# A two-layer decoder trunk on one core: four of VectorE's 32 row sums per layer move from the projections to the merge

## The chip, the core and the metric

The kernel runs on one core of a Trainium2 chip. Its engines run side by side and meet only at semaphores: TensorE (PE in the rows; PEld is its weight load), VectorE (DVE), ScalarE (ACT), GpSimd (POOL) and SyncE (SP). Here the last two do little but start DMA transfers. The metric is device time in microseconds (us) for one launch, lower is better.

## What is computed

Two layers, 256 tokens, 1024 features, all in float32. Each layer has a mixer part and a gated MLP, and both are modulated by vectors that come from a conditioning vector `c`:

```python
c_act = jax.nn.silu(c)
for l in range(DEPTH):
    mod = c_act @ ada_w[l] + ada_b[l]
    sh_m, sc_m, g_m, sh_f, sc_f, g_f = jnp.split(mod, 6, axis=-1)
    h = modulate(rmsnorm(x, mix_pre_g[l]), sh_m, sc_m)
    y = mixer_sublayer(h, w_in[l], ...)
    x = x + g_m[:, None, :] * rmsnorm(y, mix_post_g[l])
    h = modulate(rmsnorm(x, ffn_pre_g[l]), sh_f, sc_f)
    y = conv_glu(h, w_up, conv_w, conv_b, w_down)
    x = x + g_f[:, None, :] * rmsnorm(y, ffn_post_g[l])
```

The mixer runs a linear recurrence, a retention and a latent attention on one input projection, projects each to 1024 features, weighs each by a sigmoid gate (`gates[:, :, b] * y_b`), adds the three and multiplies by `w_out`.

## The kernel before

**Weights in blocks.** All weights of a layer come in 73 blocks of up to 1 MB, 40 of them in the mixer, numbered in the order of their use. A block goes through three steps. SP starts its transfer into one of three slots of `raw`. ACT rounds it to `w_hi` (`split_block` of ACT, line 630). DVE writes the remainder `raw - w_hi` to `w_lo` (`split_block` of DVE, line 1132). PE then makes three products per tile from the high and low halves (`mm3`, line 1744). PE waits for the block's `lo_ready`, and SP waits for the `lo_ready` of the block that had the slot before it. So DVE's place in its own program sets when PE may start a block. In the mixer, block 14 is the second gate input of the recurrence. Blocks 18 to 35 are the 12 gate products, two 128-column tiles each (`gate`), and the projections of the three branches (`wo`). Blocks 36 to 39 are `w_out`.

**The merge.** The twelve gated pieces are numbered m = 0 to 11. PE's order around each is written out: gate m, for the first eight also a piece of attention (scores, transpose, product with v), then the projection m. For the places of this text it is: gate 6, projection 6, transpose of pair 2, first half of gate 7, attention, second half of gate 7, scores of pair 3, projection 7, gate 8, transpose of pair 3, gate 9, projection 8, two gate rows, projection 9, gate 10, projection 10. DVE has a loop over m (from line 1599): at odd m below 8 `softmax_scores` (line 1546 on), then `merge(m)` (lines 1584 to 1591), then some sums (below), then low halves of the next blocks, at odd m below 8 with `probabilities` between them (lines 1561 and 1565). Gate 7 needs block 29, whose low half DVE makes at the end of m = 5. Projection 10 needs block 34, whose low half DVE makes at m = 9 after that piece's sums.

**The sums.** `c_act @ ada_w` is done on DVE by rows: the 6144 outputs of a layer are 48 tiles of 128 rows by 1024. One `ada_sum` (line 1125) multiplies a tile by the broadcast `c_act` in place and adds it up along the row into one column of `mraw`. The mixer of a layer has 32 of them. `mixer_sums` puts one behind the low half of each of the blocks 9 to 20, `merge_sums` says how many stand behind each merge. The first eight feed `gate_column(l, 0)` at m = 0.

**Their transfers.** POOL loads the tiles into `adw`, which has two buffers, with `next_tiles` (line 548): tile n is started when sum n - 2 is done, since both use buffer n % 2. POOL runs its program in order: between the tiles stand the `halves_turned` transfers, which swap halves of rotary rows and wait for DVE (`kt_t`, `qt_t`).

**The latent norms.** After block 14's low half DVE takes `reciprocal(lat_rc)` (line 1457). PE broadcasts it with two transposes (line 1917), right behind the product of block 12 (`g1`) and ahead of all its later work, so that PE's queue stands until it is there.

Of the kernel before, what the change touches and what calls it, by code (L numbers as in the profile page):

```python
# [108 lines left out]
def trunk_kernel(nc, A, consts, out):  # L109
# [85 lines left out]
    def at_slot(l, j):  # L195

        return (SLOT[j] + l) % RING

    ctx = ExitStack()
    with ctx:  # L200
# [91 lines left out]
        NT = 3 * DK  # L292
# [111 lines left out]
        def block_shape(t, l, j):  # L404

            _, k, cols = mixer_blocks[j]
            return t[:, at_slot(l, j), 0:k * cols].rearrange("p (k n) -> p k n", k=k)

        def kv_parts(t, l, j, packed):


            v = t[:, at_slot(l, j), :].bitcast(F32) if packed == "read" else t[:, at_slot(l, j), :]
            if packed:
                v = v.rearrange("p (k two h n) -> p k two h n", k=KVK, two=2, h=HEADS)
                return [v[:, :, i] for i in range(2)]
            v = v.rearrange("p (k h two n) -> p k h two n", k=KVK, two=2, h=HEADS)
            return [v[:, :, :, i] for i in range(2)]

        def uq_parts(t, l, j, packed):


            v = t[:, at_slot(l, j), 0:QK * 4 * DQK]
            if packed == "read":
                v = v.bitcast(F32)
            if packed:
                v = v.rearrange("p (k n) -> p k n", k=QK)
                nope = v[:, :, 0:2 * P].rearrange("p k (h n) -> p k h n", h=4)
                odd, even = (v[:, :, 2 * P + 64 * i:2 * P + 64 * i + 64].rearrange("p k (h n) -> p k h n", h=2) for i in range(2))
            else:
                v = v.rearrange("p (k h n) -> p k h n", k=QK, h=4)  # L430
                nope, odd, even = v[:, :, :, 0:64], v[:, :, 1:4:2, 64:DQK], v[:, :, 0:4:2, 64:DQK]
            return [nope, odd, even]
# [87 lines left out]
        @blk.gpsimd  # L520
        def _(pool):
            pool.sem_inc(lo_ready.s, RING)
            pool.sem_inc(blk_used.s, RING)
            nc.gpsimd.memset(wbd[:], 0.0).then_inc(wbd_zero, 1)


            ada_v = A["ada_rows"].rearrange("l (t p) d -> p (l t) d", p=P)
            TILES = 2 * NT * L - ADA0
            assert TILES % 2 == 0

            def load(n, slot):
                pool.dma_start(adw[:, slot, :], ada_v[:, bass.ds(n + ADA0, 1), :].rearrange("p a d -> p (a d)")).then_inc(adw_in[slot], 16)  # L532

            pool.wait_ge(ada0_red, ADA0 - len(ON_PE))
            pool.wait_ge(ada0_used, len(ON_PE))
            pool.wait_ge(wbd_zero, 1)

            def recurrence_weights(l):

                for m, name in enumerate(("lru_wa", "lru_wx")):  # L540
                    for b in range(2):
                        blockw = A[name][l].rearrange("(i b) h k -> b h i k", b=2)[b]
                        pool.dma_start(wbd[64 * b:64 * b + 64, m, :, 64 * b:64 * b + 64], blockw).then_inc(wbd_in.s, 16)

            pool.wait_ge(hi_ready.s, hi_ready.at(0, 3))
            recurrence_weights(0)

            def next_tiles(first, last):

                for n in range(first, last):  # L550
                    pool.wait_ge(ada_red.s, n - 1)
                    load(n, n % 2)

            def halves_turned(dst, src, half, landed_sig):

                for p in range(0, P, half):
                    q = p ^ half
                    pool.dma_start(dst[p:p + half], src[q:q + half]).then_inc(landed_sig.s, 16)

            def turn(l, i):  # L560

                two = slice(2 * (i % 2), 2 * (i % 2) + 2)
                pool.wait_ge(rot_t.s, rot_t.at(l, i + 1))
                if i >= 2:
                    pool.wait_ge(rope.s, rope.at(l, i - 1))
                halves_turned(lat[:, two, :], tmp[:, two, :], 32, turn_in[i % 2])

            for l in range(L):
                t = 2 * NT * l
                for i in range(4):  # L570
                    turn(l, i)
                    if l == 0 and i == 1:
                        load(0, 0)
                        load(1, 1)
                next_tiles(t + 2, t + 6)
                pool.wait_ge(kt_t.s, kt_t.at(l, 1))
                halves_turned(lat[:, 1, :], lat[:, 0, :], 16, kt_in)
                next_tiles(t + 6, t + 11)
                pool.wait_ge(qt_t.s, qt_t.at(l, 1))
                halves_turned(turned_q, rot_tmp, 16, qt_in)  # L580
                next_tiles(t + 11, t + NT)
                if l + 1 < L:
                    pool.wait_ge(lr_ev.s, lr_ev.at(l, 2))
                    recurrence_weights(l + 1)
                next_tiles(t + NT, min(t + 2 * NT + 2, TILES))
# [466 lines left out]
        def _(dve):  # L1052
# [69 lines left out]
            def ada_sum(l, n):  # L1122

                dve.wait_ge(adw_in[n % 2], (l * NT + n // 2 + 1) * 16)
                V.scalar_tensor_tensor(adw[:, n % 2, :], adw[:, n % 2, :], 1.0, cbc[:], ALU.mult, ALU.mult,  # L1125
                                       accum_out=mraw[:, n % NT:n % NT + 1]).then_inc(ada_red.s, 1)
# [7 lines left out]
            def split_block(l, j):  # L1134
                if j == J[("c", 2)]:
                    r = block_shape(raw, l, j)
                    h = w_hi[:, at_slot(l, j), :].bitcast(F32).rearrange("p (k n) -> p k n", k=DK)
                    d = w_lo[:, at_slot(l, j), :].rearrange("p (k n) -> p k n", k=DK)
                    dve.wait_ge(hi_ready.s, hi_ready.at(l, j + 1))
                    V.tensor_tensor(d[:, :, 0:P], r[:, :, 0:P], h[:, :, 0:P], ALU.subtract)  # L1140
                    V.tensor_tensor(d[:, :, P:2 * P].rearrange("p k (q n) -> p k q n", q=4),
                                    r[:, :, P:P + 32].unsqueeze(2).to_broadcast([P, DK, 4, 32]),
                                    h[:, :, P:2 * P].rearrange("p k (q n) -> p k q n", q=4),
                                    ALU.subtract).then_inc(lo_ready.s, 1)
                elif j == J[("ukv", 0)]:
                    dve.wait_ge(hi_ready.s, hi_ready.at(l, j + 1))
                    for d, r, h in zip(kv_parts(w_lo, l, j, True), kv_parts(raw, l, j, False), kv_parts(w_hi, l, j, "read")):
                        v = V.tensor_tensor(d, r, h, ALU.subtract)
                    v.then_inc(lo_ready.s, 1)
                elif j in (J[("uq", 0)], J[("uq", 1)]):  # L1150
                    dve.wait_ge(hi_ready.s, hi_ready.at(l, j + 1))
                    for d, r, h in zip(uq_parts(w_lo, l, j, True), uq_parts(raw, l, j, False), uq_parts(w_hi, l, j, "read")):
                        v = V.tensor_tensor(d, r, h, ALU.subtract)
                    v.then_inc(lo_ready.s, 1)
                elif j < NM:
                    _, k, cols = mixer_blocks[j]
                    n = k * cols
                    s = at_slot(l, j)
                    split_lo(l, j, w_lo[:, s, 0:n], raw[:, s, 0:n], w_hi[:, s, 0:n].bitcast(F32))
                else:  # L1160
                    s = at_slot(l, j)
                    split_lo(l, j, w_lo[:, s, :], raw[:, s, :], w_hi[:, s, :].bitcast(F32))
# [155 lines left out]
                V.scalar_tensor_tensor(flat2(CD, c).rearrange("p (h n) -> p h n", n=64), vsum[:, c, :].unsqueeze(2).to_broadcast([P, 8, 64]),  # L1318
                                       -1.0 / 64, heads, ALU.mult, ALU.add).then_inc(v_ev.s, 1)

            mixer_sums = {j: n for n, j in enumerate(range(9, 21))}
            merge_sums = (2, 1, 2, 2, 2, 1, 2, 1, 2, 1, 2, 2)
            assert len(mixer_sums) + sum(merge_sums) == NT + DK

            def mixer_split(l, j):
                split_block(l, j)
                if j in mixer_sums:
                    ada_sum(l, mixer_sums[j])

            for l in range(L):  # L1330
# [121 lines left out]
                ret_scores(0)  # L1452
                ret_scores(1)
                silu(0)
                split_block(l, 14)
                dve.wait_ge(cs_sd.s, cs_sd.at(l, 1))
                V.reciprocal(lat_rc[:], lat_sd[:]).then_inc(cs_rc.s, 1)
                ada_sum(l, mixer_sums[14])
                dve.wait_ge(l_at.s, l_at.at(l, 2))
                dve.wait_ge(l_aa.s, l_aa.at(l, 1))  # L1460
                V.scalar_tensor_tensor(h32[:, 4:8, :], EF[:, 0:4, :], 1.0, h32[:, 4:8, :], ALU.add, ALU.mult).then_inc(l_v.s, 1)
# [137 lines left out]
                for m in range(12):  # L1599
                    j = J[("gate", 0, 0)] + 3 * (m // 2)  # L1600
# [654 lines left out]
```

## Time and profile before

| | |
|---|---|
| time, median of 3 runs | 943.44 us (943.15 to 944.29) |
| the profiled execution: its own time, and its span | 944.29 us, 942.4 us |
| PE busy | 917.9 us, 97% of the span |
| VectorE (DVE) busy | 730.7 us, 78% |
| ScalarE (ACT) busy | 522.2 us, 55% |
| granted TensorE clock, mean | 0.992 of full speed |

Times in rows are microseconds from the start of the span unless they say ns. Layer 0's mixer runs from about 35 to 282 us, layer 1's from about 492 to 737 us. `[1.75 <-ACT w_hi L630]` behind a row means that the engine stood idle 1.75 us before it and that this ended the wait. DVE's own order is fixed, so a wait of one instruction delays all behind it.

### The profile page before, as it was taken

To read this page: it belongs to the slowest core of one execution; us is meant where nothing else is said; L and a number is where in the kernel's file an instruction comes from. 1 tells how busy PE (TensorE), PEld (TensorE's weight loads), DVE (VectorE), ACT (ScalarE), POOL (GpSimd) and SP (SyncE) were. 2 spreads that over 40 slices of the span, in tenths; PEclk is the share of its full clock that TensorE was granted. 3 is DMA by queue.
4 is the path that set the end of the run, shared out by engine and by line. 5 is a ranking of instruction groups with operands and counts; after the bars stand their busy time and mean duration, and the time that the engine had idled before them with its cause. 6 is when DMAs were issued, how large, how long until landed. Compare 5 with 4: busy or idle time off the path is not lost.

```text
span 942.4 us, 17075 instructions
## 1 busy us (share of the span) xinstructions
PE 917.9 (97%) x6816; PEld 855.4 (91%) x6816; DVE 730.7 (78%) x988; ACT 522.2 (55%) x693; POOL 81.0 (9%) x157
## 2 busy tenths in 40 slices
PE   5999999999999999999999999999999999999997
PEld 5799999999988999999979999998998799999996
DVE  4989888888787888786886978897878687666766
ACT  4346864555458555553673585744555774555553
POOL 0122212011000000000001120210000000000000
PEclk9799999999999999999999999999999999999999
DMA  9879878676783777776545975877667456556451
GB/s 356 303 236 284 281 230 259 227 230 229 250 298 99 241 250 245 253 247 202 202 144 170 278 240 202 279 241 257 218 203 248 132 191 205 184 178 201 140 193 46
DMA packets 135131, 209.05 MB, mean 222 GB/s; under 512 B 5536, under 2 KB 104224, under 8 KB 135072
## 3 DMA queue, kind: packets, MB, share of 16 engines
q1 hardware_dynamic: 121248, 162.87, 52.8%
q0 software_dynamic: 13824, 45.36, 13.5%
q8 instruction: 42, 0.69, 0.3%
q14 instruction: 17, 0.14, 0.0%
HBM read 204.27 MB, written 1.05 MB: 218 GB/s over the span
## 4 chain that ended last, share of the span: by engine, by line
PE 88%; DVE 4%; DMA 3%; ACT 2%; SPq 2%; issue 1%; DVEq 0%; ACTq 0%
PE banks L1744 81%; DMA raw<-in_w_in 2%; DVE w_lo L1132 1%; SPq L457 1%; PE banks L2016 1%; PE banks L2019 1%; DMA adw<-in_ada_rows 1%; PE banks L1865 1%; DVE adw L1125 1%; PE banks L2026 1%; PE banks L1884 1%; DVE EF L1646 1%; PE banks L2035 1%; PE banks L1893 0%; ACT h_hi L688 0%
## 5 line engine op out<-in xcount | busy, mean ns | idle before, releaser
L1744 PE MATMUL banks<-h_lo,w_hi 128*128 128x256 f32 x1504 | 423.1, 281 | 2.2 <-DVE h_lo L1193 2.2
L1744 PE MATMUL banks<-h_hi,w_lo 128*128 128x256 f32 x1504 | 420.0, 279 | 0.0
L1744 PE MATMUL banks<-h_hi,w_hi 128*128 128x256 f32 x1504 | 419.7, 279 | 0.0
L1744 PEld LDWEIGHTS banks<-h_lo,w_hi 128*128 128x128 f32 x1504 | 282.7, 188 | 5.4 <-issue 4.0
L1744 PEld LDWEIGHTS banks<-h_hi,w_lo 128*128 128x128 f32 x1504 | 282.7, 188 | 0.9
L1744 PEld LDWEIGHTS banks<-h_hi,w_hi 128*128 128x128 f32 x1504 | 282.7, 188 | 0.0
L1132 DVE TENSOR_TENSOR w_lo<-raw,w_hi 128x2048 fp32r<-128x2048 f32 x96 | 219.2, 2288 | 30.7 <-ACT w_hi L630 30.4
L630 ACT ACTIVATE w_hi<-raw 128x2048 fp32r<-128x2048 f32 x96 | 182.7, 1913 | 108.2 <-PE banks L1744 88.2
L1646 DVE SCALAR_TENSOR_TENSOR EF<-banks,par,EF 128x254 f32<-128x254 f32 (+1 forms) x176 | 76.8, 478 | 57.4 <-ACT EF L984 52.7
L1670 DVE TENSOR_TENSOR w_lo<-raw,w_hi 128x2048 fp32r<-128x2048 f32 x42 | 96.0, 2285 | 21.4 <-ACT w_hi L1003 21.4
L1003 ACT ACTIVATE w_hi<-raw 128x2048 fp32r<-128x2048 f32 x42 | 80.4, 1913 | 36.7 <-PE banks L1744 36.7
L984 ACT ACTIVATE EF<-banks,par 128x256 f32<-128x256 f32 x88 | 44.9, 560 | 92.4 <-PE banks L1744 92.4
L532 POOL DMA_DIRECT2D adw<-in_ada_rows x80 | 43.4, 543 | 510.5 <-DVE adw L1125 357.9
L1125 DVE SCALAR_TENSOR_TENSOR adw<-adw,cbc 128x1024 f32<-128x1024 f32 x66 | 79.3, 1220 | 7.1 <-DMA adw<-in_ada_rows 5.8
L1744 PE MATMUL banks<-w_hi,oa_hi 128*128 128x512 f32 x192 | 75.9, 395 | 0.0
L1744 PE MATMUL banks<-w_hi,oa_lo 128*128 128x512 f32 x192 | 75.9, 395 | 0.0
L1744 PE MATMUL banks<-w_lo,oa_hi 128*128 128x512 f32 x192 | 75.9, 395 | 0.0
L909 ACT ACTIVATE lat<-banks 128x512 f32<-128x512 f32 x24 | 14.2, 593 | 65.7 <-PE banks L1744 65.7
L1744 PEld LDWEIGHTS banks<-w_hi,oa_hi 128*128 128x128 f32 x192 | 36.1, 188 | 8.6
L1744 PEld LDWEIGHTS banks<-w_lo,oa_hi 128*128 128x128 f32 x192 | 36.1, 188 | 7.9
L1744 PEld LDWEIGHTS banks<-w_hi,oa_lo 128*128 128x128 f32 x192 | 36.1, 188 | 7.8
L1744 PE MATMUL banks<-oa_lo,w_hi 128*128 128x256 f32 x128 | 36.8, 288 | 1.8 <-DVE w_lo L1132 1.8
(274 smaller groups left out, 1225.6 us busy)
## 6 DMA issues: line engine op xcount, KB each, us to landing
raw<-in_w_in SPq DMA_DIRECT2D x52, 1024.0 KB, 7.3
raw<-in_ffn_w_up SPq DMA_DIRECT2D x44, 1024.0 KB, 5.1
adw<-in_ada_rows POOLq DMA_DIRECT2D x80, 512.0 KB, 5.4
raw<-in_ffn_w_down SPq DMA_DIRECT2D x22, 1024.0 KB, 4.9
raw<-in_w_out SPq DMA_DIRECT2D x8, 1024.0 KB, 7.4
raw<-in_ret_wo SPq DMA_DIRECT2D x4, 1024.0 KB, 7.6
raw<-in_lru_wo SPq DMA_DIRECT2D x4, 1024.0 KB, 7.0
raw<-in_mla_wo SPq DMA_DIRECT2D x4, 1024.0 KB, 6.9
```

The costliest lines, as they stand in the source:

```text
L457: sp.dma_start(ada0_buf(n), src).then_inc(ada0_landed(n)[0], 16)
L532: pool.dma_start(adw[:, slot, :], ada_v[:, bass.ds(n + ADA0, 1), :].rearrange("p a d -> p (a d)")).then_inc(adw_in[slot], 16)
L630: A_(dst, src, ACT.Copy).then_inc(hi_ready.s, 1)
L909: A_(flat2(lat, m % 2), PS[:, gate_bank(m), :], ACT.Tanh, scale=0.5).then_inc(mg_th.s, 1)
L984: a = A_(EF[:, 2 * part + b, :], PS[:, 4 + part, T * b:T * b + T], ACT.Identity, scale=par[:, l, bass.ds(i * 2 + col["tap2"] + NFF * (1 - ...
L1003: A_(w_hi[:, slot, :], raw[:, slot, :], ACT.Copy).then_inc(hi_ready.s, 1)
L1125: V.scalar_tensor_tensor(adw[:, n % 2, :], adw[:, n % 2, :], 1.0, cbc[:], ALU.mult, ALU.mult, accum_out=mraw[:, n % NT:n % NT + 1]).then_i ...
L1132: V.tensor_tensor(dst, whole, hi, ALU.subtract).then_inc(lo_ready.s, 1)
L1646: v = V.scalar_tensor_tensor(EF[:, 2 * part + b, d:T], PS[:, 4 + part, T * b:T * b + T - d], par[:, l, bass.ds(i * 2 + col[f"tap{tap}"] + ...
L1670: V.tensor_tensor(w_lo[:, slot, :], raw[:, slot, :], w_hi[:, slot, :].bitcast(F32), ALU.subtract).then_inc(lo_ready.s, 1)
L1744: ins = MM(ps, lhs, rhs, start=first and n == 0, stop=last and n == 2)
L1865: ins = MM(PS[:, (5, 0, 3, 1)[i], T * b:T * b + T], wbd[:, i // 2, t, :], EF[:, t, :], start=True, stop=True)
```

## The change

Per layer, in both layers:

- `mixer_sums` starts at block 13 instead of 9: the sums behind blocks 9 to 12 are gone there, eight remain.
- Behind block 14 the sum now stands ahead of the two norms' reciprocal instead of behind it.
- `merge_sums` has 24 sums instead of 20: one fewer at m = 3, one more at m = 4, 6 and 8, two more at m = 9. Three stand in a row at m = 4, 6, 8 and 9.
- POOL starts six tiles behind the `kt` turn (tiles 2 to 7) where four stood ahead of it and five behind.

All 32 sums are still made, on the same tiles and in the same order.

```diff
-                next_tiles(t + 2, t + 6)
                 pool.wait_ge(kt_t.s, kt_t.at(l, 1))
                 halves_turned(lat[:, 1, :], lat[:, 0, :], 16, kt_in)
-                next_tiles(t + 6, t + 11)
+                next_tiles(t + 2, t + 8)
                 pool.wait_ge(qt_t.s, qt_t.at(l, 1))
                 halves_turned(turned_q, rot_tmp, 16, qt_in)
-                next_tiles(t + 11, t + NT)
+                next_tiles(t + 8, t + NT)
...
-            mixer_sums = {j: n for n, j in enumerate(range(9, 21))}
-            merge_sums = (2, 1, 2, 2, 2, 1, 2, 1, 2, 1, 2, 2)
+            mixer_sums = {j: n for n, j in enumerate(range(13, 21))}
+            merge_sums = (2, 1, 2, 1, 3, 1, 3, 1, 3, 3, 2, 2)
...
                 silu(0)
-                split_block(l, 14)
+                mixer_split(l, 14)
                 dve.wait_ge(cs_sd.s, cs_sd.at(l, 1))
                 V.reciprocal(lat_rc[:], lat_sd[:]).then_inc(cs_rc.s, 1)
-                ada_sum(l, mixer_sums[14])
```

The order on the engines is shown at three places. The line numbers of the changed kernel are one or two lower. Rows with `adw,mraw<-adw,cbc` are the sums, and a number at the end says how many stand in a row.

DVE around block 14, before: low half of the block, reciprocal (`lat_rc`), sum, then a step of the recurrence (`h<-EF,h`).

```order
L1132 TENSOR_TENSOR w_lo<-raw,w_hi 128x2048
L1457 RECIPROCAL lat_rc<-lat_sd 128x4
L1125 SCALAR_TENSOR_TENSOR adw,mraw<-adw,cbc 128x1024
L1461 SCALAR_TENSOR_TENSOR h<-EF,h 128x1024
L1380 TENSOR_TENSOR pbuf<-banks,cst 128x256
```

DVE at the same place with the change:

```order
L1131 TENSOR_TENSOR w_lo<-raw,w_hi 128x2048
L1124 SCALAR_TENSOR_TENSOR adw,mraw<-adw,cbc 128x1024
L1456 RECIPROCAL lat_rc<-lat_sd 128x4
L1459 SCALAR_TENSOR_TENSOR h<-EF,h 128x1024
L1379 TENSOR_TENSOR pbuf<-banks,cst 128x256
```

The sum and the reciprocal have changed places.

DVE from m = 8 on, before: attention's low halves (`oa_lo`), merge 8, two sums, merge 9, one sum, the low halves of blocks 34 and 35.

```order
L1571 TENSOR_TENSOR oa_lo<-banks,oa_hi 128x512 x2
L1589 SCALAR_TENSOR_TENSOR EF<-lat,banks 128x512
L1591 TENSOR_TENSOR h<-h,EF 128x512
L1125 SCALAR_TENSOR_TENSOR adw,mraw<-adw,cbc 128x1024 x2
L1589 SCALAR_TENSOR_TENSOR EF<-lat,banks 128x512
L1591 TENSOR_TENSOR h<-h,EF 128x512
L1125 SCALAR_TENSOR_TENSOR adw,mraw<-adw,cbc 128x1024
L1132 TENSOR_TENSOR w_lo<-raw,w_hi 128x2048 x2
```

DVE at the same place with the change:

```order
L1569 TENSOR_TENSOR oa_lo<-banks,oa_hi 128x512 x2
L1587 SCALAR_TENSOR_TENSOR EF<-lat,banks 128x512
L1589 TENSOR_TENSOR h<-h,EF 128x512
L1124 SCALAR_TENSOR_TENSOR adw,mraw<-adw,cbc 128x1024 x3
L1587 SCALAR_TENSOR_TENSOR EF<-lat,banks 128x512
L1589 TENSOR_TENSOR h<-h,EF 128x512
L1124 SCALAR_TENSOR_TENSOR adw,mraw<-adw,cbc 128x1024 x3
L1131 TENSOR_TENSOR w_lo<-raw,w_hi 128x2048 x2
```

Six sums now stand ahead of block 34's low half where three stood. At m = 4 and m = 6 likewise three sums stand between the merge and `softmax_scores` where two stood.

POOL in layer 0, as a difference. `adw<-in_ada_rows` are the tiles, `lat<-lat` and `ptb<-pbuf` the two turns:

```order
 L532 DMA adw<-in_ada_rows 128x1024 x2
 L558 DMA lat<-tmp 32x512 x8
-L532 DMA adw<-in_ada_rows 128x1024 x4
 L558 DMA lat<-lat 16x256 x8
-L532 DMA adw<-in_ada_rows 128x1024 x5
+L532 DMA adw<-in_ada_rows 128x1024 x6
 L558 DMA ptb<-pbuf 16x512 x8
-L532 DMA adw<-in_ada_rows 128x1024 x13
+L532 DMA adw<-in_ada_rows 128x1024 x16
```

The `kt` turn no longer waits behind four tiles, and three more tiles stand behind the `qt` turn.

## Rows read from the trace of the kernel before

**Rows 1.** TensorE's waits of the whole span: engine, line, releaser; total, times, longest.

```profile
PE banks L1744 <- DVE h_lo L1193: 5.2, 4, 2.3
...
PE banks L1744 <- DVE w_lo L1132: 1.8, 2, 0.9
```

**Rows 2.** Busy time by window, layer 0's mixer: window, width, busy (instructions) of PE, PEld, DVE, ACT, POOL; clock, DMA.

```profile
84.00:106.00 22.00, 22.00 (x177) 21.44 (x177) 21.93 (x36) 18.58 (x29) 6.06 (x12) 1.00 0.88 292
106.00:130.00 24.00, 24.00 (x211) 22.07 (x207) 18.27 (x34) 15.56 (x24) 2.18 (x4) 1.00 0.65 214
```

**Rows 3.** Timelines around block 14, DVE then PE: start, duration, instruction, idle before.

```profile
110.50 2.29 DVE L1132 TENSOR_TENSOR w_lo<-raw,w_hi 128x2048 fp32r<-128x2048 f32 x1 [1.12 <-ACT w_hi L630]
112.71 0.17 DVE L1457 RECIPROCAL lat_rc<-lat_sd 128x4 f32<-128x4 f32 x1
112.80 1.20 DVE L1125 SCALAR_TENSOR_TENSOR adw<-adw,cbc 128x1024 f32<-128x1024 f32 x1
...
113.92 1.22 DVE L1461 SCALAR_TENSOR_TENSOR h<-EF,h 128x1024 f32<-128x1024 f32 x1
...
113.08 0.38 PE L1917 MATMUL banks<-cst,lat_rc 128*128 128x128 f32 x2
```

**Rows 4.** The 18 tiles' transfers from 155 to 265 us, from issue to landing.

```profile
DMA to landing us min/median/max: 3.6/5.1/7.7
```

**Rows 5.** The two tiles that POOL starts at 199.85 and at 220.41 us: KB, us to landing.

```profile
adw<-in_ada_rows POOLq DMA_DIRECT2D x1, 512.0 KB, 6.8
adw<-in_ada_rows POOLq DMA_DIRECT2D x1, 512.0 KB, 7.2
```

**Rows 6.** POOL's and DVE's timelines of layer 0's merge, m = 4 to m = 7.

```profile
199.85 0.54 POOL L532 DMA_DIRECT2D adw<-in_ada_rows  x1 [9.69 <-DVE adw L1125]
...
198.33 1.22 DVE L1125 SCALAR_TENSOR_TENSOR adw<-adw,cbc 128x1024 f32<-128x1024 f32 x1
...
204.12 0.96 DVE L1546 TENSOR_TENSOR pbuf<-banks,cst 128x768 f32<-128x768 f32 x1 [3.42 <-PE banks L2019]
...
207.12 0.69 DVE L1589 SCALAR_TENSOR_TENSOR EF<-lat,banks 128x512 f32<-128x512 f32 x1 [0.79 <-PE banks L1744]
...
213.07 4.58 DVE L1132 TENSOR_TENSOR w_lo<-raw,w_hi 128x2048 fp32r<-128x2048 f32 x2
217.56 0.68 DVE L1589 SCALAR_TENSOR_TENSOR EF<-lat,banks 128x512 f32<-128x512 f32 x1
...
218.89 1.22 DVE L1125 SCALAR_TENSOR_TENSOR adw<-adw,cbc 128x1024 f32<-128x1024 f32 x1
...
224.94 0.96 DVE L1546 TENSOR_TENSOR pbuf<-banks,cst 128x768 f32<-128x768 f32 x1 [3.67 <-PE banks L2019]
...
231.94 1.03 DVE L1565 TENSOR_TENSOR pbuf<-pbuf,srec 128x256 f32<-128x256 f32 x2
```

**Rows 7.** The chain that ended last at gate 7; PE's timeline at pair 3's transpose.

```profile
216.14 2.83 PE banks L1744 x24
...
233.42 0.82 PE L2026 MATMUL banks<-cst,pbuf 128*128 128x128 f32 x6
```

**Rows 8.** The same chain at m = 8 to m = 10.

```profile
243.67 0.70 DVE EF L1589
...
245.00 1.24 DVE adw L1125 x2
246.24 0.28 issue
246.52 3.83 DMA adw<-in_ada_rows
250.35 0.02 issue
250.38 1.24 DVE adw L1125 x2
251.61 2.21 DVE w_lo L1132
253.82 0.04 issue
253.87 8.20 PE banks L1744 x68
```

**Rows 9.** Busy time by window where the granted clock changes; columns as in rows 2.

```profile
19.90:22.30 2.40, 0.00 (x0) 0.00 (x0) 1.39 (x5) 2.34 (x6) 0.00 (x0) 1.00 1.03 411
23.00:33.00 10.00, 10.00 (x38) 9.13 (x39) 9.34 (x14) 1.30 (x2) 0.00 (x0) 0.50 1.04 397
...
36.60:38.80 2.20, 0.00 (x0) 0.00 (x0) 2.20 (x3) 2.20 (x5) 0.00 (x0) 1.00 1.09 349
...
40.00:43.30 3.30, 3.30 (x10) 2.53 (x9) 3.20 (x4) 1.91 (x1) 2.62 (x4) 0.50 0.13 44
...
253.00:254.00 1.00, 0.13 (x1) 0.13 (x2) 1.00 (x2) 0.97 (x2) 0.00 (x0) 1.00 0.69 119
```

## The prediction, made before the changed kernel ran

> **What bounds the kernel now.** I read the shares of the page first: TensorE is busy 97% of the span. So a microsecond counts only if TensorE loses or gains it. Its waits come next [rows 1]: all waits for low halves of weights (`w_lo`) are two of 0.9 us, one per layer, and those for `h_lo` lie at the ends of the layer's halves, which the change does not touch. The reader is to see that nearly nothing can be won. The windows over the stretch that the four sums leave [rows 2] say the same: DVE is full (21.93 of 22 us), but PE is busy all 22 as well. The chain that ended last then shows where DVE does reach the end [rows 8]: at m = 9 a sum stands until its tile has landed, block 34's low half comes behind it, and PE waits for that. So I read DVE's order at the merge against the tiles' landings.
>
> **The four sums that leave the mixer stretch.** A sum takes 1.22 us by its row and 1.12 to 1.15 from its start to the next instruction's [rows 3]; four free 4.6 us of DVE. PE was not waiting for DVE there. DVE is pinned again soon: at block 14 it already waited 1.12 us for ACT [rows 3], and ACT's chain up to there waits for PE and for nothing that these sums held. Gain taken: 0. Its bounds: nothing is lost either, since everything on DVE comes earlier; at most 0.56 + 1.93 us a layer could be won, the time in which PE's weight loads were idle in those two windows [rows 2]. I take 0, since PE's own row has no gap. POOL's moved queue costs nothing: the `kt` turn comes earlier, tile 7 can start when the sum behind block 18 is done, just ahead of the `qt` turn, and the tiles needed at m = 0 start behind that turn as before.
>
> **Block 14.** The sum now delays the reciprocal from 112.71 to about 113.86, so it is there at about 114.03. PE's transposes stood at 113.08 [rows 3]. PE waits 0.95 us. Bounds 0.9 and 1.2 (the whole sum). DVE's next step moves by only 0.1.
>
> **Three sums in a row.** With two buffers the third tile can start only when the first sum is done. The row gives the distance: sum at 198.33, its buffer's next tile issued at 199.85, so 1.52 us after the sum's start [rows 6]. Landing takes 3.6 to 7.7 us [rows 4], so a third sum always stands.
>
> m = 4. One sum fewer at m = 3 lets the merge come 0.5 us earlier (the rest of 1.15 is lost to ACT's high half). The sums then start at 197.8, the tile goes out at 199.35, and lands 6.8 us later like its neighbour [rows 5], at 206.15. The sum ends at 207.3. Before, DVE was idle until 204.12 waiting for scores [rows 6]; that cover of 3.4 us hides part. `softmax_scores` is 3.2 late, merge 5 (which itself waited for PE until 207.12) 2.3 late, and so is block 29's low half: done at 217.55 instead of 215.3. Gate 7 started at 216.14 [rows 7]. PE waits 1.4 us.
>
> m = 6. Merge 6 at 219.75 instead of 217.56, its sums from 221.1, the tile out at 222.6. Its neighbour landed after 7.2 us [rows 5], with the same three blocks in flight at the same distance, so I take that: 229.8. The sum ends at 231.0, and `softmax_scores`, which stood at 224.94, is 6.1 late [rows 6]. What now is late is the probabilities of pair 3: they ended at 232.9 and now end at about 239.0, and PE's transpose, at 233.42 before [rows 7], moves to 239.0. That is 5.6 us, with gate 7's 1.4 in it. Bounds: at a landing of 3.6 both sums end under the cover, 0; at 7.7 both times, 7.0. I take 5.6, from the neighbours.
>
> m = 8 and 9. Counted from merge 8's end (245.0 before), which moves with PE. Before, block 34's low half was done at 8.8 [rows 8]. Now: sums at 0 and 1.15; the third tile issued at 1.5, landing after 3.8 at 5.35, its sum done at 6.5; merge 9 (1.4) at 7.9; a sum to 9.1; the next tile issued at 6.9, landed at 10.7, sum to 11.9; the last issued at 9.5, landed at 13.3 (or 14.6 at the median of 5.1 [rows 4]), sum to 14.5; low half 2.2. The end is at 16.7 (or 18.0), so 7.9 to 9.2 later; I take 8.0, as little else is in flight then. The work that covered the old wait is used up, as PE was already 0.9 late. Queued behind these sums are merge 9, blocks 34 and 35; projection 10 and all of PE's later work wait for them. Bounds: 1.6 (six sums with no wait) and, with 7.7 at all three, 17.
>
> **The clock.** In rows the granted clock falls to half (1.2 instead of 2.4 GHz) around two places, both after PE was idle: after 2.4 us without a matmul, for 10 us with only small ones, and after 2.2 us, for 3.3 us of full work [rows 9]. After the 0.9 us ahead of 253.87 it stayed at full. The new stalls of 4.2 us (pair 3) and 8.9 us (projection 10, with its old 0.9) are longer than those that let it fall. Full work follows, so I price each by the second: 3.3 us at half is 1.65 us lost. Four such stalls: 6.6. Bounds 0 and 5 each. The Trainium skill says the same of its direction (TensorE: Matmul & The Clock Gate, "HAM oscillation — how this bites in real kernels"): an engine that waits long for a DMA starts again at the slow clock, each time.
>
> **The sum.** Per layer 0.95 + 5.6 + 8.0 = 14.55; layer 1 has the same order and nearly the same landings, so twice that, 29.1; with the clock 35.7. The profiled execution took 944.3 (span 942.4), 0.85 above the median: 944.3 + 35.7 = **980.0 us**.
>
> **Rivals.**
>
> *The clock holds.* Same stalls, no fall: 944.3 + 29.1 = 973.4. For it: the 0.9 us gap didn't lower it. Against it: both gaps above 2 us did.
>
> *Tiles land fast.* If a lone tile behind others lands near the minimum of 3.6 [rows 4], the third sums of m = 4 and 6 end just under DVE's idle time there, and PE loses only 0.95 + 7.8 and one fall of 1.65: 944.3 + 2 x 10.4 = 965. Against it: the neighbours took 6.8 and 7.2, as weight blocks were in flight. The Trainium skill has a fit for this path (DMA: Bandwidth & Descriptors, "Anatomy of one DMA — SWDGE (gpsimd) path"): about 2.0 us plus the bytes at 436 GB/s, which makes 3.2 us for a tile, an estimate. By that rule the sum would be about 963, as the m = 9 chain also shortens. The trace's quiet tiles come near it (3.6 to 3.8), the busy ones do not.
>
> *It is worse.* A late low half also frees `raw` late, so blocks 30 to 34 start later; where a transfer of 7 to 8 us then ends behind ACT's turn, or the clock stays at half for 10 us as in the first place of rows 9, each layer loses 5 more: 990 to 1000.
>
> *Not slower.* The time could stay if PE were secretly held in the mixer stretch: at most 2.5 us a layer come back [rows 2]. That pays 0.95 + 1.6, the price when no third sum waits at all, so it decides only if a tile lands within 0.8 us: 944. Landings of 3.6 and up speak against it; nothing in the waits is for it.
>
> **How the numbers follow.** Forecast with falls of the clock 0.55 (975 to 989), the clock holds 0.15, fast tiles 0.13, worse 0.11, smaller mixtures below 963 0.03, not slower 0.03. The range of 8 in 10 takes the first three: 962 to 990. A measurement of this kernel can tell about 0.2% (1.9 us) from no change: slower by more 0.97, within 0.02, faster 0.01.
>
> **What would show it.** Right: PE waits at the transposes of line 1917's successor (about 0.9), at gate 7 (1.4), at pair 3's transpose (4) and for block 34's low half (8 to 9), in both layers; DVE waits for DMA before the third sums of m = 4, 6, 8, 9, and before the second and third of m = 9; half clock behind the long ones. Wrong: if DVE's waits are there but PE's at m = 7 are not, the landings were short; if the clock row stays at 1.00, the clock's term falls; if PE has gained before 106 us, the mixer stretch did hide a wait.

## The result, and the profile after

The changed kernel takes 978.04 us (median; 977.27 to 979.02), the kernel before beside it on the same chip 943.38 us. The ratio is 1.0366, with a 95% interval of 1.0349 to 1.0384: slower by 34.7 us. The forecast was 980.0 with a range of 962 to 990. The profiled execution's span is 976.4 us against 942.4, so 34.0 of it can be looked for in the trace. Line numbers of the changed kernel are one or two lower.

The page of the changed kernel: busy time by engine, the granted clock by slices, and the chain that ended last by engine.

```profile
PE 925.5 (95%) x6816; PEld 862.0 (88%) x6816; DVE 731.5 (75%) x988; ACT 521.7 (53%) x693; POOL 80.6 (8%) x157
...
PEclk9799999999889999999999999999997999999999
...
PE 73%; DVE 11%; DMA 6%; ACT 4%; issue 4%; SPq 2%; DVEq 0%; ACTq 0%
```

DVE has no more to do than before (731.5 us against 730.7), and yet it now stands in the chain with 11%, and DMA with 6%. The same work has come to stand where it waits.

The waits of the whole span: engine, line, releaser; total, times, longest. These rows answer to [rows 1].

```profile
PE banks L1742 <- DVE w_lo L1131: 20.1, 4, 9.4
PE banks L2024 <- DVE pbuf L1563: 7.2, 2, 3.6
PE banks L1742 <- DVE h_lo L1192: 4.7, 4, 1.7
...
PE banks L1915 <- DVE lat_rc L1456: 1.2, 2, 0.6
...
DVE adw L1124 <- DMA adw<-in_ada_rows: 35.6, 11, 6.4
```

The wait for low halves has grown from 1.8 to 20.1 us, and two releasers are new: the probabilities (`pbuf`, 7.2 us) and the norms' reciprocal (`lat_rc`, 1.2 us). Together that is 26.7 us. The last row is the source of all but `lat_rc`: DVE now stands 35.6 us for tiles, where it stood 5.8. `lat_rc` comes late through DVE's own order at block 14.

TensorE's timeline has the places. Start, duration, instruction, idle before; four rows of layer 0, then the same four of layer 1.

```profile
113.09 0.43 PE L1915 MATMUL banks<-cst,lat_rc 128*128 128x128 f32 x2 [0.53 <-DVE lat_rc L1456]
...
213.38 0.39 PE L1742 MATMUL banks<-ob_lo,w_hi 128*128 128x256 f32 x1 [0.69 <-DVE w_lo L1131]
...
238.11 0.88 PE L2024 MATMUL banks<-cst,pbuf 128*128 128x128 f32 x6 [3.56 <-DVE pbuf L1563]
...
268.06 0.58 PE L1742 MATMUL banks<-oa_lo,w_hi 128*128 128x256 f32 x1 [8.77 <-DVE w_lo L1131]
...
585.43 0.43 PE L1915 MATMUL banks<-cst,lat_rc 128*128 128x128 f32 x2 [0.63 <-DVE lat_rc L1456]
...
686.29 0.38 PE L1742 MATMUL banks<-ob_lo,w_hi 128*128 128x256 f32 x1 [1.25 <-DVE w_lo L1131]
...
710.95 1.54 PE L2024 MATMUL banks<-cst,pbuf 128*128 128x128 f32 x6 [3.61 <-DVE pbuf L1563]
...
741.25 0.58 PE L1742 MATMUL banks<-oa_lo,w_hi 128*128 128x256 f32 x1 [9.40 <-DVE w_lo L1131]
```

The four rows of a layer are the norms' transposes, projection 6, the transpose of pair 3, and projection 10. The second is not where the prediction put it. Its left operand is `ob`, a branch's output, so it is projection 6 with block 28, and not gate 7, whose operand is `h`.

The chain that ended last, at m = 4 to m = 7 and at m = 8 to m = 10 (start, duration, piece). It answers to [rows 6] and [rows 8].

```profile
198.06 1.16 DVE adw L1124 x2
199.21 0.28 issue
199.50 5.78 DMA adw<-in_ada_rows
205.34 1.11 issue
206.45 0.08 DVE adw L1124
206.53 0.88 DVE pbuf L1544
...
220.21 1.16 DVE adw L1124 x2
221.37 0.28 issue
221.65 7.21 DMA adw<-in_ada_rows
228.92 1.11 issue
230.12 0.88 DVE pbuf L1544
...
251.39 1.16 DVE adw L1124 x2
252.54 0.28 issue
252.83 3.88 DMA adw<-in_ada_rows
256.77 1.11 issue
...
260.73 3.82 DMA adw<-in_ada_rows
264.62 1.11 issue
265.81 2.21 DVE w_lo L1131
268.06 2.08 PE banks L1742 x8
```

This pattern repeats four times in layer 0: DVE's sum frees a buffer, POOL starts the tile 1.5 us after that sum's start, the transfer takes 5.78, 7.21, 3.88 and 3.82 us, and the next sum stands until it is there. The chain is on DVE and DMA where it was on PE before. Layer 1 has the same places with one more link, as DVE also waits 0.71 us at m = 9 for the tile of the first sum, which had been started right behind another:

```profile
726.61 5.83 DMA adw<-in_ada_rows
```

The windows of layer 0 at and behind the two long stalls (window, width, busy of PE, PEld, DVE, ACT, POOL, then clock, DMA share, GB/s), which answer to [rows 9].

```profile
236.00:238.10 2.10, 0.00 (x0) 0.00 (x0) 2.07 (x6) 0.79 (x2) 0.90 (x2) 1.00 0.00 0
238.10:239.40 1.30, 1.29 (x11) 1.30 (x12) 1.30 (x1) 0.38 (x1) 1.30 (x3) 1.00 0.60 132
239.50:242.90 3.40, 3.40 (x18) 3.40 (x18) 1.99 (x2) 2.13 (x2) 0.70 (x2) 0.51 0.81 254
...
263.40:268.00 4.60, 0.00 (x0) 0.00 (x0) 3.43 (x4) 0.00 (x0) 1.07 (x2) 0.50 0.51 155
268.10:273.50 5.40, 5.40 (x25) 5.40 (x26) 4.92 (x3) 0.00 (x0) 0.00 (x0) 0.50 0.88 286
273.70:280.00 6.30, 6.30 (x57) 6.30 (x56) 4.16 (x7) 0.60 (x1) 1.08 (x2) 1.00 0.99 383
```

Behind pair 3's stall PE starts again at full clock for 1.3 us, then the clock is at half for 3.4 us of full work, which loses 1.7 us. At projection 10 it falls inside the stall and stays at half for 5.5 us behind it, which loses 2.75 us. In 5.40 us at half PE starts 25 products, in 6.30 us at full 57.

**Where the 34.0 us are.** New waits of PE 26.7. The clock 7.6 (4.45 in layer 0, 3.1 in layer 1, from windows of the same kind). About 0.15 more at each of the eight waits, 1.2: in a stream the products last 0.28 us and start 0.12 us apart, and a wait loses that overlap too. From gate 8's start at 228.73 to pair 3's transpose, for instance, it is 5.82 us without the wait of 3.56, and it was 5.67 before. Off goes 0.5 at the `h_lo` waits, and 1.7 at the start of the run, where of the two profiles only the one before has a stretch at half clock from 40.0 to 43.3 us [rows 9]. That is 33.3; 0.7 us stay without a place.

### The profile page after: what moved, and what is told of

The parts are those of the page before. It is cut to its first block, busy times and chain, and to the rows that moved or that the text cites. A ratio compares the mean times of both kernels' runs of the same rounds, so it can differ in the third digit from the quotient of the medians.

```text
span 976.4 us, 17075 instructions
## 1 busy us (share of the span) xinstructions
PE 925.5 (95%) x6816; PEld 862.0 (88%) x6816; DVE 731.5 (75%) x988; ACT 521.7 (53%) x693; POOL 80.6 (8%) x157
## 4 chain that ended last, share of the span: by engine, by line
PE 73%; DVE 11%; DMA 6%; ACT 4%; issue 4%; SPq 2%; DVEq 0%; ACTq 0%
PE banks L1742 69%; DMA adw<-in_ada_rows 4%; DVE w_lo L1131 4%; DVE adw L1124 2%; DMA raw<-in_w_in 2%; SPq L457 1%; ACT w_hi L629 1%; DVE h L1589 1%; DVE EF L1587 1%; PE banks L1863 1%; DVE EF L1644 1%; PE banks L1891 0%; ACT pbuf L914 0%; ACT h_hi L687 0%; PE banks L2014 0%
## 5 line engine op out<-in xcount | busy, mean ns | idle before, releaser
L1124 DVE SCALAR_TENSOR_TENSOR adw<-adw,cbc 128x1024 f32<-128x1024 f32 x66 | 79.6, 1222 | 36.8 <-DMA adw<-in_ada_rows 35.6
L1742 PE MATMUL banks<-oa_lo,w_hi 128*128 128x256 f32 x128 | 38.6, 302 | 18.2 <-DVE w_lo L1131 18.2
L1742 PEld LDWEIGHTS banks<-oa_lo,w_hi 128*128 128x128 f32 x128 | 25.9, 202 | 20.3 <-DVE w_lo L1131 18.9
```

Source lines behind the costliest of these rows:

```text
L1742: ins = MM(ps, lhs, rhs, start=first and n == 0, stop=last and n == 2)
```

## The experiments

Each was run beside the kernel before; its median then lay between 943.73 and 943.98 us. "The change" is the changed kernel, of which some of them are edits; the others are edits of the kernel before. Where an expectation speaks of gate 7's stall, projection 6 of the row above is meant.

**Two sums everywhere.** The change with no third sum anywhere.

```diff
-            merge_sums = (2, 1, 2, 1, 3, 1, 3, 1, 3, 3, 2, 2)
+            merge_sums = (2,) * 12
```

> The change with the same 8 sums in the mixer stretch and the same 24 in the merge, but two behind each merge and never three. My theory (a third sum stands until a tile has landed that could start only after the first): no wait of 6 us at m = 4 and 6; left are the late reciprocal (1.2 for both layers), about 1 us a layer at gate 7 or pair 3 from one more sum at m = 5 and 7, and a wait for block 34 of about 2.6 instead of 0.9 us: 950 us (947 to 953), clock row full in the merge. Rival (24 sums are too many for DVE in the merge, however they stand): close to the change's 978.

Measured: 960.97 us, ratio 1.0187 (1.017 to 1.0204). Two everywhere instead of three in places thus saves 17 of the 34.7 us, but 950 was missed by 11. Its trace shows why. DVE at m = 9, then PE (start, duration, instruction, idle before):

```profile
252.54 1.23 DVE L1124 SCALAR_TENSOR_TENSOR adw<-adw,cbc 128x1024 f32<-128x1024 f32 x1 [1.50 <-DMA adw<-in_ada_rows]
...
256.09 1.23 DVE L1124 SCALAR_TENSOR_TENSOR adw<-adw,cbc 128x1024 f32<-128x1024 f32 x1 [2.31 <-DMA adw<-in_ada_rows]
...
171.38 0.39 PE L1742 MATMUL banks<-oa_lo,w_hi 128*128 128x256 f32 x1 [1.21 <-DVE w_lo L1131]
...
259.58 0.38 PE L1742 MATMUL banks<-oa_lo,w_hi 128*128 128x256 f32 x1 [4.39 <-DVE w_lo L1131]
```

A pair behind a pair is not free: m = 9 follows m = 8 after only 1.4 us of merge, so both its tiles are still on their way, and PE waits 4.39 us at projection 10 (2.88 in layer 1). With that the clock falls, for 3.4 us in each layer. And the second sum at m = 1, which the change doesn't have, holds a projection's block for 1.21 and 1.13 us. The rule "only a third sum waits" falls; what counts is the time since the buffer was freed.

**The triples apart.** The kernel before, its mixer stretch and block 14 untouched, with the triples of m = 8 and 9 alone, then those of m = 4 and 6 alone.

```diff
-            merge_sums = (2, 1, 2, 2, 2, 1, 2, 1, 2, 1, 2, 2)
+            merge_sums = (2, 1, 1, 1, 2, 1, 1, 1, 3, 3, 2, 2)
```

> The kernel before with its 12 + 20 sums, POOL order and reciprocal, but three sums at m = 8 and three at m = 9 (taken from m = 3, 6 and 7... one fewer at m = 3, 2 and 6). My theory: PE waits about 9.1 us for block 34's low half instead of 0.9, and half clock follows: +8.2 and +2.8 a layer, 965.4 us (962 to 968). Rival (the end of the merge is only late because m = 4 and 6 were): below 950.

Measured: 963.79 us, ratio 1.0212 (1.0195 to 1.0229).

```diff
-            merge_sums = (2, 1, 2, 2, 2, 1, 2, 1, 2, 1, 2, 2)
+            merge_sums = (2, 1, 1, 1, 3, 1, 3, 1, 2, 1, 2, 2)
```

> The kernel before, still 12 + 20 sums, with three sums at m = 4 and at m = 6 (one fewer at m = 2 and 3 each), and m = 8 and 9 as before. My theory: PE waits 1 us at gate 7, 3.6 at pair 3's transpose, 3.4 us of half clock behind it cost 1.7: +6.3 a layer, 956 us (952 to 959). With e2 the two parts should add up to the change but for its reciprocal: +12.6 and +22.0 beside +34.7. Rival (the stalls overlap, and the end of the merge would hide what m = 4 and 6 lose): 944 to 946.

Measured: 957.62 us, ratio 1.0143 (1.0126 to 1.016). Both come within 2 us of what was expected. The costs add up: 20.1 + 13.9 = 34.0 us against 34.7 for the change, which has the reciprocal besides. Each of the three has an interval of about 1.6 us to either side, so within some 3 us nothing of the change's cost or gain sits in the mixer stretch or in POOL's queue. The waits in the traces are near those of the change: 19.2 us for low halves in the first (18.2 at projection 10 in the change), 7.7 us for probabilities in the second (7.2).

**Waits for tiles without their sums.** The change, with the tiles of the third sums not loaded while their sums still run. First five per layer, those of the third sums and of m = 9's second, then also tile 25, that of m = 9's first sum. The edit to `ada_sum`, not shown, lets these sums wait for no landing: they work on what lies in the buffer, so these kernels leave five and six tiles of each layer out of the modulation.

```diff
-                    load(n, n % 2)
+                    if n % (2 * NT) not in (16, 20, 24, 26, 27):
+                        load(n, n % 2)
```

> The change, but the tiles that a third sum (or m = 9's second and third) stood for, numbers 16, 20, 24, 26 and 27 of each layer, are not loaded: the sum runs on what lies in the buffer, as the kernel's modulation then leaves these tiles out. All 32 sums keep their place and length. My theory: the landings are the cost, not the sums. Left are the reciprocal (1.2) and three sums more ahead of block 34 (1.6 a layer): 948 us (946 to 951), clock full. Rival (the sums' own 1.15 us each are what delays the low halves): above 960.

Measured: 955.36 us, ratio 1.0122 (1.0105 to 1.0139), 7 above the expectation. I had overlooked the one tile that was still loaded ahead of block 34. DVE at m = 9:

```profile
251.74 1.22 DVE L1130 SCALAR_TENSOR_TENSOR adw<-adw,cbc 128x1024 f32<-128x1024 f32 x1 [2.01 <-DMA adw<-in_ada_rows]
```

It waited 2.01 us, which made PE's wait at projection 10 4.66 us, with a fall of the clock for 3.4 us behind it in each layer. So that tile was taken out as well:

```diff
-                    if n % (2 * NT) not in (16, 20, 24, 26, 27):
+                    if n % (2 * NT) not in (16, 20, 24, 25, 26, 27):
```

> e4 with tile 25 of each layer not loaded either (m = 9's first sum, which in e4 waited 2.0 us since its tile could start only after m = 8's second sum); the modulation leaves out these six tiles. Theory (e4's rest above 948 was this one landing and the half clock it set off): PE waits 2.6 instead of 4.7 us for block 34, no half clock: 948.5 us (946.5 to 951). Rival (the sums' own time on DVE costs it): 955 as e4.

Measured: 949.31 us, ratio 1.0065 (1.0049 to 1.008), within 1 us of the expectation. PE's waits of this kernel (total, times, longest):

```profile
PE banks L1748 <- DVE w_lo L1137: 5.2, 2, 2.6
...
PE banks L1921 <- DVE lat_rc L1462: 1.2, 2, 0.6
```

This splits the result: 978.04 - 949.31 = 28.7 us come from waiting for tiles (with the clock that these waits bring down), 5.5 us are the sums' own time ahead of block 34 and the reciprocal. These kernels also move less data, which the split counts to the waits; that other transfers gained by it was not tried. The 2.0 us of tile 25 alone were worth 6.0 us in the two layers by the medians and 7.8 between the profiled executions: 4.1 are PE's waits (4.66 to 2.6 us each) and 3.4 the clock, which was at half for 3.4 us in each layer and stays at full in the second kernel's profile. Two of that kernel's four runs had a mean clock of 0.991 and 0.989 instead of 0.999, and took 1.9 and 3.2 us more than the profiled one.

**The clock.** TensorE is kept busy with matmuls of constants in the two long stalls of each layer; nothing else changes. The first lengths were 12 and 34 calls.

```diff
                 merge_gate(m)
+                pe.wait_ge(mg_y.s, mg_y.at(l, 7))
+                keep_going(0, 12)
                 mla_transpose(3)
...
                     merge_gate(m)
+                    if m == HEADS + 2:
+                        keep_going(3, 34)
                     merge_product(m)
```

> The change with matmuls into a free bank while PE stands: 12 ahead of pair 3's transpose and 34 ahead of projection 10, so that the stalls stay but PE isn't idle in them. My theory: the half clock that cost about 1.7 and 2.8 us a layer is gone and nothing else moves: 978 - 9 = 969 us (967 to 972), clock row at 1.00 in both merges. Rival (the half clock costs nothing, as PE waits again anyway): 978 or a little more.

Measured: 984.11 us, ratio 1.0429 (1.0413 to 1.0445), slower than the change. PE's timeline, the first of the two places:

```profile
232.96 5.34 PE L1772 MATMUL banks<-cst 128*128 128x256 f32 x24
```

A call is two matmuls, not one. The 24 took 5.34 us where the stall is 3.6, and the 68 of the second place some 15 where it is 9. The clock was at full all along, but the filling itself had become the bound. That run says nothing on the clock's price. With 7 and 18 calls the filling is shorter than the stalls:

```diff
-                keep_going(0, 12)
+                keep_going(0, 7)
...
-                        keep_going(3, 34)
+                        keep_going(3, 18)
```

> e5 with fillers that fit: 7 and 18 calls, by e5's rows 0.446 us each, 3.1 and 8.0 us in stalls of 3.6 and 8.8. e5's fillers took 5.3 and about 15 us and so cost some 8.2 a layer more than the stalls. Theory (the half clock costs 4.4 us a layer): 969 us, clock row full. Rival (it costs nothing): 978.

Measured: 969.23 us, ratio 1.0267 (1.0252 to 1.0283), as expected. Its trace at the two places:

```profile
234.23 3.19 PE L1772 MATMUL banks<-cst 128*128 128x256 f32 x14
...
238.01 0.87 PE L2024 MATMUL banks<-cst,pbuf 128*128 128x128 f32 x6 [0.60 <-DVE pbuf L1563]
...
266.61 0.38 PE L1742 MATMUL banks<-oa_lo,w_hi 128*128 128x256 f32 x1 [1.26 <-DVE w_lo L1131]
```

The stalls are nearly as long as before: 3.19 + 0.60 at pair 3, and the filling and PE's waits for low halves, probabilities and the reciprocal come to 27.9 us against 28.5. At three of the four places DVE still ends them; at layer 1's pair 3 no wait is left behind the filling. The time falls by 8.8 us, 0.6 of which can be the shorter stalls. So the clock is a cost of its own here, and the rest of the 34.7 is in the main the stalls.

**The reciprocal.** The change with the old order at block 14, and the kernel before with the new order there and nothing else.

```diff
-                mixer_split(l, 14)
+                split_block(l, 14)
                 dve.wait_ge(cs_sd.s, cs_sd.at(l, 1))
                 V.reciprocal(lat_rc[:], lat_sd[:]).then_inc(cs_rc.s, 1)
+                ada_sum(l, mixer_sums[14])
```

> The change with the reciprocal ahead of block 14's sum again, nothing else. My theory: PE's waits of 0.5 and 0.6 us at the norms' transposes go and nothing takes their place: 976.8 us, 0.12% less. Rival (the merge's waits hang on DVE and tiles, so PE only waits the same amount more there): 978.0.

Measured: 974.87 us (971.87 to 977.95), ratio 1.0331 (1.0307 to 1.0354). PE's waits at the norms' transposes are gone. But the profiled execution also had no stall at projection 6, since the third tile at m = 4 landed after 5.2 us, and the runs spread over 6 us. Of the 3.2 us gained, only the 1.2 of that wait can be put down to the edit. The next run tries it by itself.

```diff
-                split_block(l, 14)
+                mixer_split(l, 14)
                 dve.wait_ge(cs_sd.s, cs_sd.at(l, 1))
                 V.reciprocal(lat_rc[:], lat_sd[:]).then_inc(cs_rc.s, 1)
-                ada_sum(l, mixer_sums[14])
```

> The kernel before with nothing changed but block 14's sum ahead of the reciprocal. By the prediction's term: PE waits 0.95 us per layer at the norms' transposes, as DVE has the other four sums ahead here: +1.9, 945.5 us. By what the changed kernel showed (0.53 and 0.63): +1.2, 944.7. Nothing lost: 943.7.

Measured: 945.57 us (10 runs) against 943.78 (20 runs), ratio 1.0024 (1.0013 to 1.0035). It costs something, 1.2 to 3.3 us in both layers. PE's wait in its trace is 1.3 us in total; the forecast's 1.9 lies in the interval too, so the runs don't tell the two apart.

**A version with less at m = 9.** If sums ahead of block 34 cost time, the one that stood there before is worth moving as well, to block 8 in the mixer stretch.

```diff
-            mixer_sums = {j: n for n, j in enumerate(range(9, 21))}
-            merge_sums = (2, 1, 2, 2, 2, 1, 2, 1, 2, 1, 2, 2)
+            mixer_sums = {j: n for n, j in enumerate(range(8, 21))}
+            merge_sums = (2, 1, 2, 2, 2, 1, 2, 1, 2, 0, 2, 2)
```

> The kernel before with m = 9's one sum moved away, to behind block 8 (13 + 19 sums). It is the sum whose tile came 1.6 us late and held block 34. My theory: PE's 0.9 us wait per layer goes, nothing is late in its place, since DVE waited 1.5 us just behind block 8: 941.6 us, 0.19% less than before. Rival (block 34 also waits for ACT's high half, or one more sum early makes another low half late): 943.4 or more.

Measured: 960.71 us, ratio 1.0182 (1.0165 to 1.02), 19 above the expectation. POOL's timeline, then DVE's:

```profile
139.76 3.85 POOL L558 DMA_DIRECT2D ptb<-pbuf  x8 [12.63 <-DVE pbuf L1505]
143.60 1.08 POOL L532 DMA_DIRECT2D adw<-in_ada_rows  x2
...
149.45 1.23 DVE L1125 SCALAR_TENSOR_TENSOR adw<-adw,cbc 128x1024 f32<-128x1024 f32 x1 [7.77 <-DMA adw<-in_ada_rows]
```

I had moved the sum on DVE and not its tile on POOL. The tiles stood behind the `qt` turn, which itself waits 12.63 us for DVE; so the sum stood 7.77 us. Behind it the reciprocals of the heads' variances came late, and so did ACT's copies of them (`lat`, line 887), for which PE waits 14.5 us in the two layers; the clock fell for 10.2 us in each. With the tiles put ahead of that turn:

```diff
-                next_tiles(t + 6, t + 11)
+                next_tiles(t + 6, t + 13)
                 pool.wait_ge(qt_t.s, qt_t.at(l, 1))
                 halves_turned(turned_q, rot_tmp, 16, qt_in)
-                next_tiles(t + 11, t + NT)
+                next_tiles(t + 13, t + NT)
```

> e7 with POOL's queue mended: seven tiles instead of five ahead of the qt turn, so that tiles 11 and 12 don't stand behind it. Theory: e7's loss was one sum's wait of 7.8 us for tile 11, behind which DVE's variance reciprocals and PE's head scales stood; with it gone the sum at m = 9 leaves PE's 0.9 us per layer and nothing else: 941.7 us, 0.2% under the kernel before. Rival (13 sums in the mixer stretch are one too many for DVE itself): 945 or more.

Measured: 941.78 us (11 runs) against 943.78 (20 runs), ratio 0.9981 (0.9971 to 0.9991), as expected. PE's waits for `w_lo` are gone from the trace. It beats both kernels, by 2.0 us the one before, and it is the only version of this idea here that gained.

## Why the prediction was right, and where it was off

**What bounds the kernel, and the mixer stretch.** Right. The gain there was taken at 0, and the costs of the four triples sum to the whole without it: 34.0 us for the two kernels whose mixer stretch keeps its sums, 34.7 for the change. The traces show it more closely for layer 0. From the end of PE's wait near 39 us until it is ready for block 14's transposes it takes 72.8 to 73.5 us in the seven traces with eight sums in the stretch, and 72.9 to 73.4 in the four with 12 or 13 whose clock is at full at 40 us. The four sums held nothing of PE there, and of the upper bound of 2.5 us a layer nothing showed.

**Block 14: 0.95 taken, 0.53 and 0.63 measured.** The mechanism is right, DVE's sum stands between low half and reciprocal:

```profile
109.51 2.29 DVE L1131 TENSOR_TENSOR w_lo<-raw,w_hi 128x2048 fp32r<-128x2048 f32 x1 [1.11 <-ACT w_hi L629]
111.72 1.22 DVE L1124 SCALAR_TENSOR_TENSOR adw<-adw,cbc 128x1024 f32<-128x1024 f32 x1
...
112.86 0.17 DVE L1456 RECIPROCAL lat_rc<-lat_sd 128x4 f32<-128x4 f32 x1
```

It was delayed by the whole 1.15, as in [rows 3]. But the low half began 0.99 us earlier than there and PE arrived 0.52 us earlier (113.09 - 0.53 = 112.56, against 113.08). The removed sums are not the reason: where they all stay and only the order at block 14 is changed, the low half begins at 109.57 and PE waits 0.63. That both come earlier goes with the clock: only the trace of before and one other have the stretch at half from about 40 us, and theirs are the two latest low halves (110.50 and 111.50, the others 108.8 to 110.0). But the margin between the two moves as well. In the seven traces with the new order PE waits 0.53 to 0.63 us in layer 0, and with the old order nothing in three and 0.33 to 0.52 in three. One trace of before gave 0.95 to two decimals where the margin itself moves by half a microsecond; what moves it stays open.

**m = 4: 1.4 taken at gate 7, 0.69 and 1.25 measured at projection 6.** This step failed as to its place. The prediction followed block 29's low half to gate 7. Block 28's low half comes one step earlier on DVE (211.04 to 213.33), and PE needed it for projection 6 at 212.69. Once PE had waited there, gate 7 found its low half ready. The size was off in layer 0 because the tile landed after 5.78 us, not the neighbour's 6.8; in layer 1 it took 6.34.

**m = 6: 5.6 taken in all, 4.25 and 4.86 measured** (projection 6 and pair 3 together). The tile took 7.21 us against an assumed 7.2, the sum was the last thing ahead of `softmax_scores`, and the probabilities were what PE found missing, as put. The transpose had 3.56 us of wait against 4.2.

**m = 8 and 9: 8.0 more taken, 7.9 and 8.5 measured** (8.77 and 9.40, less the old 0.9). In layer 0 the assumed chain is there tile by tile: landings of 3.88, 3.68 and 3.82 us for 3.8 three times. In layer 1 it ran through a tile that the prediction had in time. The tile of m = 9's first sum starts right behind another and took 5.83 us, so that sum stood 0.71 us, about the 0.63 by which this wait is the longer. The same tile cost 1.50 us with two sums everywhere and 2.01 with five tiles not loaded. The upper bound of 17 comes out at some 15.5 by the prediction's own chain; nothing rests on it.

**The clock: 6.6 taken, 7.6 by the windows.** The four falls belong to the stalls that they were put at. The size missed in one of them: 3.3 us at half were assumed behind projection 10's stall and 5.5 came in layer 0. In both layers the clock was at half for 10.2 us there, as in the first place of [rows 9]; what of it falls behind PE's restart is what costs, 5.5 us in layer 0, where it fell 4.0 us into the stall, and 3.3 us in layer 1, where it fell 2.5 us into it. The direction that the Trainium skill gives (TensorE: Matmul & The Clock Gate, "HAM oscillation — how this bites in real kernels") holds here for three of the four long waits, which started PE again at 1.2 GHz; behind layer 0's 3.56 us it started at 2.4 GHz and fell 1.3 us later. Filling the waits gave 8.8 us back.

For the price it set aside the 10 us of the first place in [rows 9] as work with only small matmuls. They were so until 28.8 us; from there on PE ran products of 128x512, still at half until 33.1 us. The prediction argued that both gaps above 2 us had let the clock fall. Other traces don't bear that out. At the place of the second gap of [rows 9] the kernel that beats both has this row, and the clock stays at 1.00 behind it:

```profile
39.02 0.47 PE L1744 MATMUL banks<-w_hi,h_lo 128*128 128x512 f32 x1 [2.28 <-DVE h_lo L1193]
```

Three traces have it so, with waits of 2.04 to 2.28 us; in two others, with 2.26 and 2.27, it fell. The time at half doesn't repeat either: the triples at m = 4 and 6 alone have a stall of 4.09 us in layer 0 with 6.8 us at half. So four times 1.65 us came near the measured 7.6 in part by luck.

**The sum.** By layer 17.1 us of waits and clock, 34.2 in all against the 35.7 of the forecast. Of the 1.5 us between them, the terms of waits were 2.5 us too large and the clock 1.0 too small; they partly cancel. The forecast stood on the profiled execution, 0.9 us above the median, and that is about half of the 2.0 us by which 980.0 was too high.

**The rivals.** *The clock holds* (973.4) falls by the windows, and by the run with filled stalls. *Tiles land fast* (965) falls for m = 4 and 6, by 5.78 and 7.21 us. The landings at m = 8 and 9 were in layer 0 as short as it wanted, and the forecast had them so. The fit of the Trainium skill (DMA: Bandwidth & Descriptors, "Anatomy of one DMA — SWDGE (gpsimd) path"), 3.2 us as an estimate for a tile, is 0.5 to 0.7 us below this trace's quiet tiles and less than half of the busiest; the measured landings decide. *It is worse* named a clock at half for 10 us. That happened, but 4.7 and 6.9 us of it lay inside the stalls; nor did blocks of weights come late, as ACT's waits for `in_w_in` are 19.3 us against 20.0 before. *Not slower* needed a PE held in the mixer stretch, and there was none.

## What to carry to other kernels

With two buffers, a row of work on one engine is free only as far as each buffer was freed one landing ago. Count the landing from the instruction that frees the buffer, and count pairs behind pairs as well as triples: here 28.7 of 34.7 us were waits for tiles with the clock behind them, and work moved out of a stretch where PE lacked nothing gained nothing there. Whoever moves a consumer must move its transfer in every queue that it stands in; the same idea cost 17 us with the tile behind a turn and gained 2 us with it ahead. And a stall of some microseconds on a full TensorE should be priced with what the clock takes behind it, here 1.5 to 2.8 us for each of the four.

## What the runs showed of the hardware

- Stalls of PE of 3.56 and 3.61 us in the change went with 3.4 us at half clock, those of 8.8 and 9.4 us with 10.2 us at half, counted from the fall; in another kernel one of 4.09 us went with 6.8. Waits of 2.6 us at projection 10 (the profile with six tiles not loaded) left the clock at full; one of 2.88 us there (two sums everywhere, layer 1) went with 3.4 us at half.
- The same wait does not always have the same effect on the clock: near 39 us it fell after waits of 2.26 and 2.27 us in two traces, and stayed at full after 2.04, 2.26 and 2.28 us in three.
- A tile of 512 KB took 3.7 to 3.9 us at m = 8 and 9, 4.9 and 5.83 us there when it was started 1.14 us behind another, and 5.2 to 7.2 us at m = 4 and 6. The same tile of layer 0 at m = 4 took 5.78 us in the change and 5.2 us in a variant. Such scatter moves whole stalls in and out of sight.
- A matmul of 128x256 in float32, on constants and at full clock, took 0.22 us in a row (24 in 5.34 us).
